# A hybrid decoder trunk on one core: the routing stage rebuilt by token tile, with constant products on TensorE

## The diff under test

- *Out projection.* c0 and c1 are multiplied for tile 0 first, then for tile 1 (`tile_out` counts tile 0's halves). DVE adds and multiplies by the gain one tile and half at a time (`add_tile`, `gain_tile`). PE turns blocks of `h` instead of `xn` (`turn_h`); POOL has multiplied the gain into the router weights (`gcol`, `router_set`). The turns of tile 0 and of half of tile 1, and tile 0's logits, stand inside tile 1's products.
- *Squares and root.* ACT sums them by half rows; POOL adds the halves and forms the root for each tile (`rstd_0`, `rstd_done`).
- *Choice.* `choose` takes each tile by MAX and MAX_INDEX, 5 DVE steps each, tile 0's ahead of tile 1's last logits.
- *Selection.* `sel` is made from the count in PSUM; the slots, `sel_end` and the rows of the scatter move from DVE to POOL, 21 steps.
- *Gather.* It takes tile 0's rows first; only its fourth matmul waits for tile 1's low part, which DVE makes after `sel`.
- *Splits.* `U_MOE` is split in four pieces among this, `U_MOE + 1` after the gather; the copies `rows_n` follow that on ACT.
- *Constants.* `spin(n)` issues n matmuls of 512 columns, xT by itself, into the free bank S1: 2, 2, 5 and 2 of them.

```diff
@@ -819,36 +826,73 @@
...
+            def turn_h(t, half):
+                j = A_OUT[1] + half
+                pe.wait_ge(a_free[j % 2], 2 * (j // 2) + t + 1)
+                transposes(T_FN[1] + 2 * t + half,
+                           [h[:, t, (4 * half + i) * P:(4 * half + i + 1) * P] for i in range(4)])
+            def logits(t, half):
+                transposed(T_FN[1] + 2 * t + half)
+                if t == 0 and half == 0:
+                    a_job(A_RT)
+                    pe.wait_ge(router_set, 1)
+                for kk in range(4 * half, 4 * half + 4):
+                    last = nc.tensor.matmul(A[A_RT % 2][t][:, 0:E], xnT[:, kk, t * P:(t + 1) * P], wr[:, kk, :],
+                                            start=kk == 0, stop=kk == KD - 1)
...
+                    last.then_inc(route_mm, 1)
+            def spin(n):
+                for _ in range(n):
+                    nc.tensor.matmul(S[(S_MOE + 1) % 2][:, :], xT[0][:, 0:P], xT[0][:, 0:512], start=True, stop=True)
+            rows_4()
+            pair = [A[(A_OUT[1] + c) % 2] for c in range(2)]
+            beside = {(1, 0, 0): lambda: (transposed(att.t_out(4)), turn_h(0, 0)),
+                      (1, 0, 2): lambda: (transposed(att.t_out(5)), turn_h(0, 1)),
+                      (1, 1, 2): lambda: turn_h(1, 0),
+                      (1, 1, 3): lambda: (logits(0, 0), logits(0, 1))}
+            for t in range(NT):
+                for c in range(2):
+                    u = U_OUT[1][2][c]
+                    for kk in range(4):
+                        if (t, c, kk) in beside:
+                            beside[t, c, kk]()
+                        if t == 0:
+                            split_ready(u, kk)
+                        last = three(pair[c][t][:, :], [a[:, 4 + kk, t * P:(t + 1) * P] for a in xTv],
+                                     (part(hi, u, kk, 0, 512), part(lo, u, kk, 0, 512)), False, kk == 3)
+                    last.then_inc(used if t else tile_out, 1)
+            logits(1, 0)
+            spin(2)
+            turn_h(1, 1)
+            pair, total = a_job(A_RT + 1), A[A_RT % 2][0][:, E:2 * E]
+            mask = rt[:, 0]
...
+            nc.tensor.matmul(total, ones[:, :], mask[:, 0, :], start=True, stop=False)
+            spin(2)
+            logits(1, 1)
+            spin(5)
+            pe.wait_ge(mask_done, 2)
+            nc.tensor.matmul(pair[1][:, 0:E], tris[:, :], mask[:, 1, :], start=False, stop=True
+                             ).then_inc(route_mm, 1)
+            nc.tensor.matmul(total, ones[:, :], mask[:, 1, :], start=False, stop=True
+                             ).then_inc(route_mm, 1)
+            spin(2)
...
@@ -857,13 +901,11 @@
...
+                        for n, (src, t) in enumerate(((xs[0], 0), (xs[1], 0), (xs[0], 1), (xs[1], 1))):
+                            if b == 0 and i == 0 and n == 3:
+                                pe.wait_ge(xs_done, NT)
+                            last = nc.tensor.matmul(bank[:, i * P:(i + 1) * P], src[:, t, d * P:(d + 1) * P],
+                                                    sel[:, t * P:(t + 1) * P], start=n == 0, stop=n == 3)
...
-            pe.wait_ge(xs_done, NT)
+            pe.wait_ge(xs_done, 1)
+            pe.wait_ge(xs_hi, NT)
@@ -1239,32 +1282,52 @@
...
+            def router_in(t, half):
+                j = T_FN[1] + 2 * t + half
+                act_copy(xnT[:, 4 * half:4 * half + 4, t * P:(t + 1) * P], t_bank(j)
+                         ).then_inc(t_free[j % 2], 2)
+            def half_square(t, half):
+                j, n = A_OUT[1] + half, N_FN[1]
+                act.wait_ge(a_free[j % 2], 2 * (j // 2) + t + 1)
+                if half or t:
+                    act.wait_ge(half_summed, t + half)
+                if t:
+                    act.wait_ge(ssum_done, 2 * n + t)
+                done = ssum_done if half else half_summed
+                nc.scalar.activation(junk[:, half * 512:(half + 1) * 512], h[:, t, half * 512:(half + 1) * 512],
+                                     ACT.Square, accum_out=half_sum[:, t, half:half + 1]).then_inc(done, 1)
+            def rows_hi(t):
+                act.wait_ge(xn_done, XN_OF["fn1"] + 2 * t + 2)
+                if t:
+                    act.wait_ge(rstd_done, N_FN[1] + 1)
+                else:
+                    act.wait_ge(rstd_0, 1)
                 nc.scalar.activation(xs[0][:, t, :], xn[:, t, :], ACT.Copy, scale=scaled(N_FN[1], t)
                                      ).then_inc(xs_hi, 1)
...
+            router_in(0, 0)
+            half_square(0, 0)
+            router_in(0, 1)
+            half_square(0, 1)
+            rows_hi(0)
+            half_square(1, 0)
+            router_in(1, 0)
+            split(U_MOE, 0, (0,))
+            half_square(1, 1)
+            router_in(1, 1)
+            rows_hi(1)
+            split(U_MOE, 0, (1, 2, 3))
             act.wait_ge(rt_exp_in, 1)
             nc.scalar.activation(r1[:, 3, :], r1[:, 2, :], ACT.Exp).then_inc(rt_exp, 1)
...
@@ -1303,6 +1366,11 @@
             gathered_hi(T_MOE, 0)
+            split(U_MOE + 1)
+            act.wait_ge(route_mm, NT)
+            for t in range(NT):
+                nc.scalar.activation(rows_n[:, t, :], xn[:, t, :], ACT.Copy, scale=scaled(N_FN[1], t)
+                                     ).then_inc(rows_ready, 1)
@@ -1722,64 +1790,82 @@
...
+            def add_tile(t, c):
+                j = A_OUT[1] + c
+                if t:
+                    dve.wait_ge(used, U_OUT[1][2][c] + 1)
+                else:
+                    dve.wait_ge(tile_out, c + 1)
+                cols = slice(c * 512, (c + 1) * 512)
+                nc.vector.tensor_tensor(h[:, t, cols], A[j % 2][t][:, :], h[:, t, cols], ALU.add
+                                        ).then_inc(a_free[j % 2], 1)
+            def gain_tile(t, c):
+                j = A_OUT[1] + c
+                dve.wait_ge(a_free[j % 2], 2 * (j // 2) + t + 1)
+                cols = slice(c * 512, (c + 1) * 512)
+                nc.vector.tensor_tensor(xn[:, t, cols], h[:, t, cols], GB1[:, cols], ALU.mult).then_inc(xn_done, 1)
+            def rows_lo(t):
                 dve.wait_ge(xs_hi, t + 1)
                 nc.vector.scalar_tensor_tensor(xs[1][:, t, :], xn[:, t, :], rstd[:, N_FN[1], t:t + 1],
                                                xs[0][:, t, :].bitcast(F32), ALU.mult, ALU.subtract
                                                ).then_inc(xs_done, 1)
+            mask, lg, oh1, oh2 = (rt[:, i] for i in (0, 1, 3, 4))
+            def choose(t):
+                j = A_RT
+                if t:
+                    dve.wait_ge(rstd_done, N_FN[1] + 1)
+                else:
+                    dve.wait_ge(rstd_0, 1)
+                dve.wait_ge(route_mm, t + 1)
+                nc.vector.scalar_tensor_tensor(lg[:, t, :], A[j % 2][t][:, 0:E], rstd[:, N_FN[1], t:t + 1],
+                                               br[:, :], ALU.mult, ALU.add).then_inc(a_free[j % 2], 1)
+                dve.wait_ge(a_free[j % 2], 2 * (j // 2) + t + 1)
+                step(nc.vector.max(top[:, t, :], lg[:, t, :]))
+                step(nc.vector.max_index(which[:, t, :], top[:, t, :], lg[:, t, :]))
+                step(nc.vector.tensor_tensor(rt[:, 3:5, t, :], lane[:, :].unsqueeze(1).to_broadcast([P, 2, E]),
+                                             which[:, t, 0:2].unsqueeze(2).to_broadcast([P, 2, E]), ALU.is_equal))
+                nc.vector.tensor_tensor(mask[:, t, :], oh1[:, t, :], oh2[:, t, :], ALU.add).then_inc(mask_done, 1)
+            add_tile(0, 0)
+            add_tile(0, 1)
+            dve.wait_ge(gb1_in, 80)
+            gain_tile(0, 0)
+            gain_tile(0, 1)
+            add_tile(1, 0)
+            gain_tile(1, 0)
+            rows_lo(0)
+            add_tile(1, 1)
+            dve.wait_ge(rout_in, 32)
+            choose(0)
+            gain_tile(1, 1)
+            choose(1)
+            dve.wait_ge(mask_done, NT)
+            dve.wait_ge(consts, 2)
...
+            dve.wait_ge(route_mm, NT + 1)
             for t in range(NT):
...
+                last = nc.vector.tensor_scalar(sel[:, t * P:(t + 1) * P], iota, A[j % 2][t][:, 0:1],
+                                               mask[:, t, 0:1], ALU.is_equal, ALU.mult)
+            last.then_inc(sel_done, 1)
+            dve.wait_ge(route_mm, NT + 2)
+            for t in range(NT):
+                nc.vector.tensor_copy(ahead[:, t, :], A[j % 2][t][:, 0:E]).then_inc(a_free[j % 2], 1)
+            nc.vector.tensor_reduce(r1[:, 7, 0:1], A[A_RT % 2][0][:, E:2 * E], AX.X, ALU.max).then_inc(ahead_set, 1)
+            dve.wait_ge(ahead_set, 1)
+            nc.vector.tensor_tensor(r1[:, 2, :], top[:, :, 1], top[:, :, 0], ALU.subtract).then_inc(rt_exp_in, 1)
+            rows_lo(1)
...
@@ -1824,38 +1910,22 @@
...
+            split(U_MOE, 0, (0,))
+            gathered_lo(T_MOE, 0, (0,))
+            split(U_MOE, 0, (1, 2))
+            gathered_lo(T_MOE, 0, (1,))
```

(30 more changed lines are left out.)

161 lines of the change are left out of this document (38 added, 123 removed).

## The program it belongs to

```
h = h + jnp.concatenate([mix, mem_out], axis=-1) @ w_out       # 1536 rows
xn = rms_norm(h, ffn_norm[layer])
logits = (x @ w_router) + b_router                             # 1024 x 8
top_vals, top_idx = lax.top_k(logits, 2)
weights = softmax(top_vals);  gates = sum(one_hot(top_idx) * weights)
for e in range(8):
    out = out + gates[..., e:e+1] * (silu(x @ w_gate[e]) * (x @ w_up[e])) @ w_down[e]
```

## Baseline

| | us |
|---|---|
| median of 3 runs | 1028.74 (1028.16 to 1028.97) |
| the profiled execution | 1028.85 |
| its span, first to last instruction | 1027.1 |

### Profiler output for the unedited kernel

The page is one execution under the profiler, slowest core; times in us unless marked ns, Lnnn a source line. Parts: engine busy times, 40 slices in busy tenths (PEclk is TensorE's granted clock), DMA queues, the critical chain, the costliest instruction groups (busy, mean ns, idle before and its releaser), DMA issues.

```text
span 1027.1 us, 15045 instructions
## 1 busy us (share of the span) xinstructions
PE 997.5 (97%) x5324; PEld 896.7 (87%) x5324; DVE 759.8 (74%) x920; ACT 652.7 (64%) x865; POOL 38.6 (4%) x62
## 2 busy tenths in 40 slices
PE   7999999999999999999989999999999999999996
PEld 6987879989998898988779898898989889898984
DVE  4657665557456566766569989898998988989898
ACT  4655344444344445555558787878878787887973
POOL 1301000000000100000010000000000000000020
PEclk9999999999999999999969999999999999999998
DMA  9653597868645657334729999999999999999992
GB/s 320 214 165 123 186 314 244 264 220 281 216 170 196 210 151 196 112 103 149 240 99 387 410 387 401 343 418 350 398 377 366 415 335 407 358 390 382 359 416 113
DMA packets 120377, 287.14 MB, mean 280 GB/s; under 512 B 11537, under 2 KB 55585, under 8 KB 120338
## 3 DMA queue, kind: packets, MB, share of 16 engines
q1 hardware_dynamic: 117762, 277.63, 75.5%
q0 software_dynamic: 2576, 8.97, 2.5%
HBM read 269.81 MB, written 16.78 MB: 279 GB/s over the span
## 4 chain that ended last, share of the span: by engine, by line
PE 83%; DVE 8%; ACT 3%; DMA 3%; issue 2%; POOL 1%; SPq 0%; POOLq 0%; ACTq 0%; DVEq 0%
PE A L506 21%; PE A L507 21%; PE A L508 21%; PE S L508 4%; PE S L507 4%; PE S L506 4%; DVE lo L1360 3%; PE T L551 2%; PE T L923 1%; ACT hi L983 1%; DMA raw<-in_moe_w_up 1%; DMA raw<-in_moe_w_down 1%; DMA raw<-in_gm_w_in 1%; PE T L586 1%; PE T L863 1%
## 5 line engine op out<-in xcount | busy, mean ns | idle before, releaser
L1360 DVE TENSOR_TENSOR lo<-raw,hi 128x896 fp32r<-128x896 f32 (+4 forms) x518 | 568.8, 1156 | 117.9 <-ACT hi L983 116.8
L983 ACT ACTIVATE hi<-raw 128x896 fp32r<-128x896 f32 (+4 forms) x518 | 484.0, 1003 | 147.0 <-PE A L508 123.5
L506 PE MATMUL A<-lo,xT_hi 128*128 128x448 f32 (+2 forms) x964 | 350.2, 363 | 2.4 <-DVE xT_lo L1391 2.4
L508 PE MATMUL A<-hi,xT_hi 128*128 128x448 f32 (+2 forms) x964 | 346.8, 360 | 0.0
L507 PE MATMUL A<-hi,xT_lo 128*128 128x448 f32 (+2 forms) x964 | 346.7, 360 | 0.0
L506 PEld LDWEIGHTS A<-lo,xT_hi 128*128 128x128 f32 x964 | 181.7, 188 | 18.0 <-DVE xT_lo L1391 3.0
L508 PEld LDWEIGHTS A<-hi,xT_hi 128*128 128x128 f32 x964 | 181.4, 188 | 16.1
L507 PEld LDWEIGHTS A<-hi,xT_lo 128*128 128x128 f32 x964 | 181.5, 188 | 15.1
L506 PE MATMUL S<-lo,xT_hi 128*128 128x512 f32 x224 | 88.5, 395 | 0.0
L508 PE MATMUL S<-hi,xT_hi 128*128 128x512 f32 x224 | 87.5, 391 | 0.0
L507 PE MATMUL S<-hi,xT_lo 128*128 128x512 f32 x224 | 87.4, 390 | 0.0
(11 more groups left out here) (213 smaller groups left out, 869.1 us busy)
## 6 DMA issues: line engine op xcount, KB each, us to landing
raw<-in_moe_w_gate SPq DMA_DIRECT2D x64, 896.0 KB, 7.2
raw<-in_moe_w_up SPq DMA_DIRECT2D x64, 896.0 KB, 7.2
raw<-in_moe_w_down SPq DMA_DIRECT2D x64, 896.0 KB, 7.4
raw<-in_ff_w_gate SPq DMA_DIRECT2D x8, 1408.0 KB, 6.9
raw<-in_ff_w_up SPq DMA_DIRECT2D x8, 1408.0 KB, 6.7
raw<-in_gm_w_in SPq DMA_DIRECT2D x10, 1024.0 KB, 5.3
...
```

What stands on the lines that cost most here:

```text
L506: nc.tensor.matmul(out, stat[0], mov[1], start=start, stop=False)
L508: return nc.tensor.matmul(out, stat[0], mov[0], start=False, stop=stop)
L983: return nc.scalar.activation(out, in_, ACT.Copy)
L1360: nc.vector.tensor_tensor(piece(lo, SPLIT, u, i), piece(raw, RAW, u, i), piece(hi, SPLIT, u, i).bitcast(F32), ALU.subtract).then_inc(lo_do ...
```

## Timing with the edit

The kernel needs nearly the same time, 0.39% less.

| | before | after |
|---|---|---|
| median | 1028.74 us | 1024.67 us (13 runs, 1023.5 to 1027.52) |
| profiled execution | 1028.85 us | 1023.70 us |
| its span | 1027.1 us | 1021.9 us |
| mean granted clock | 0.986 | 0.993 |

The ratio is 0.9961, with a 95% interval of 0.9953 to 0.9968: faster by 0.4%, 4.1 us between the medians and 5.15 us between the two profiled executions. The forecast was 5.6 us, to 1023.3.

The account below looks back on a forecast made before the run. Bound: TensorE's idle, half-clock routing stretch, 506.4 to 529.88 us. Earlier loop start 9.1 less 1.1 stall gives 8.0; less 3.5 for the fallen clock, plus 1.1 stall covered, 5.6: 1028.85 to 1023.3 us, range 1020.2 to 1027.3.

Parts of the forecast that it names:

- Out projection: TensorE's output product, reordered by token tile: its end moves from 504.7 to 507.1, a cost of 2.4 us.
- MAX and MAX_INDEX: VectorE's two choice steps standing in no profile row: taken at 0.17 us each, 0 to 2.1 us more possible.
- The new wait: In the gather, the fourth product waits for tile 1's low rows, ready at 515.45: TensorE stands about 2.1 us.
- The clock: TensorE's clock holds through the choice, falls in or shortly after the gather's pause; costs 3.5 us, less a covered 1.1 stall.
- Rival 1: The forecast itself: the clock falls at the gather, 1023.3 us, chance 0.42.
- sel_end: Last expert's selection on GpSimd, slowed beside VectorE's two-input instructions: ready at 519.0 to 520, 0.6 us on the path.
- Third unit: Third expert unit's pieces from ScalarE come at 530.4, wanted at 529.3: TensorE stalls 1.1 us in the loop.
- Weights: Fourth expert unit's weights requested near 519.8, the fifth at 524.6, wanted at 534 and later: nothing on the path.
- rival 4: The weights' DMA sets the pace of the expert loop: 4.4 us gained, 1024.4 us, chance 0.08.
- Rival 2: The clock holds to the expert loop: 8.0 us gained, 1020.8 us, chance 0.26.
- Rival 3: Constants do not hold the clock, which falls near 508 to 510: 1027.1 us, chance 0.12.
- Rival 5: GpSimd's TENSOR_TENSOR steps cost 0.24 us a column, TensorE lacks the third unit some 16 us: 1034 us, chance 0.05.

Follow-up runs that it names:

- the first profile: The changed kernel, unaltered, in the profiled execution of the result table: 1023.70 us.
- the third: The changed kernel run again without an edit, its third profiled execution: 1025.17 us; median of that repeat 1023.26 us, ratio 0.9946.
- the kernel where the clock stays up: Against the changed kernel: five more constant products in the gather's pause and one after every four gather products; 1022.64 us, ratio 0.9938.
- two edited kernels: Changed kernel with pause and gather constants plus ScalarE's row scalings earlier, median 1021.71 us; with pause constants plus `sel_end` on VectorE, median 1022.06 us.

## Looking back

### Why the prediction was right, and where its steps were off

- *Out projection.* Forecast end 507.1, measured 506.6. Tile 1's logits end at 510.8 against 511.3, and the choice at 512.07 against 512.35.
- *MAX and MAX_INDEX.* Taken at 0.17 each, with 2.1 us as the other bound. Measured 0.17, and 0.09 + 0.16 for the index: the choice of the lower end was right.
- *Selection.* Forecast 513.25, measured 513.26.
- *The new wait.* Placed rightly, behind the third product and released by the low rows, but mis-sized: 2.1 us forecast, 0.9 idle measured, and so outside the forecast's own sign of one gap of 2.1. The low rows were done at 514.88, not 515.45, since the steps between overlap and cost 0.34 and not 0.9, and the gather began 0.26 behind the selection's end.
- *The clock.* Rival 1, "the clock falls at the gather", is what the profile shows: at 515.30, behind the pause. That the pause is what lets it fall there rests on ten profiles with constants. In the three with the pause it fell at 515.30 to 516.72. In five of the seven with the pause filled or gone it fell behind the gather, in TensorE's next wait or after it (519.41 and 521.87), or not before the loop's end. In the other two it had fallen at 507.7 already, ahead of the pause, which this does not explain. The low stretch reached further than forecast, 4.37 us into the loop and not 2.4. The term of 1.1 us for the loop's half rate was 2.0 (523.2 less 521.17).
- *sel_end.* Forecast 0.6 us on the path. In the first profile it was not on it (519.01 against 520.9); in the third it was. The step held only the case of a fast gather: a slow one can hide it.
- *Third unit.* Forecast: a stall of 1.1 with the clock up, covered with the clock down. Measured 1.4 in the kernel where the clock stays up, 0.9 (1.08 less a product) where it came back early, none where it came back late. The working of this term has a slip: 518.8 and the seven durations make 528.4, not 529.4. The overlap of 1.0 that is then taken off was 0.2 in the kernel where the clock stays up (519.96 to 529.40, for a sum of 9.6), so 528.4 came out right by two errors.
- *Weights.* Nothing on the path, as forecast for this kernel. With the loop some 2 us earlier, and its first gap closed, they are: rival 4 is the next bound and not this one.
- *Rival 2* (the clock holds, 1020.8): in none of the three profiles. It took constants in the pause and in the gather, or no pause, and gave 1022.6 and 1021.1.
- *Rival 3* (the clock falls early and the constants run at half rate, 1027.1): in none of the three profiles, but in those of two edited kernels, where the clock fell at 507.7: 1026.5 and 1027.2 us. Without the constants an early fall leaves 1024.5: 1.4 us of the rival's price are the constants themselves, and the clock also comes back earlier. Whether the turns have a part in the early fall, as the prediction considers, no run tells: none leaves them out.
- *Rival 5*: GpSimd's small steps cost 0.2 to 0.3 alone. Refuted. Its 1034 us does not follow from its wait of 16 us either: 1028.85 - 9.1 + 16 is 1035.8.
- *Chances*: the sum given as 0.86 for a faster kernel comes to 0.85.

The sum came out at 5.5 us counted at the loop's start, where 5.6 was forecast, by errors that cancel. That part is luck. The loop started at 521.17 and not at 522.0: `sel_end` 0.6 less, the fourth product 0.5 earlier, the turns 0.3 less, the slow part of the gather 0.6 more. And its half rate cost 0.9 more.

In the time it is 5.15 between the profiled executions and 4.1 in the medians. What failed is the step from the one to the other: one execution's sum was taken for the median, while nine of 22 executions took 1025.1 us or more. The one of these with a profile lost 0.8 us to GpSimd's selection and the count's load behind it, and started the stage 0.6 later. Two more had a clock that was low for longer, and one a mean clock of 0.939. What the other five lost was not shown. Of the 0.4 us between 5.5 and 5.1 the spacing of products takes 0.3, between the 13th and the 97th (last section).
